# Mid sums of log decays with 128 moving columns, in the chunk sums' banks

### Which function is being tuned?

```python
log_a = jax.nn.log_sigmoid((a_lo @ wa2 + ba).astype(f32)) / GLA_GATE_NORMALIZER
b = jnp.cumsum(log_a, axis=2)          # per chunk
q_dec = q * jnp.exp(b)
k_inv = k * jnp.exp(-b)
k_tail = k * jnp.exp(b_last - b)
scores = jnp.einsum('bnchk,bnshk->bnhcs', q_dec, k_inv)
```

### Which lines change?

The constants `cums` hold two 128x128 blocks: `(s <= t) - mid` and `(s < t) - mid`. The mid sum used column 0 of the second block; now all 128 of its columns move, the product goes to the PSUM place that the chunk sum of the same chunk and feature tile takes later, and column 0 of it is read. As the chunk sums overwrite these places from the first chunk on, TensorE waits for the exponentials of the mid sums ahead of chunk 0 in place of chunk 4.

```diff
-        mids = gla_b[:, 3, 0:NC * GF].rearrange("p (c f) -> p c f", f=GF)
+        mids = cum[:, :, :, 0]
...
                     for f in range(GF):
-                        ins = g_mm(mids[:, c, f:f + 1], la[:, c, f * P:(f + 1) * P], k.const["cums"][:, P:P + 1],
+                        ins = g_mm(cum[:, c, f, :], la[:, c, f * P:(f + 1) * P], k.const["cums"][:, P:2 * P],
                                    start=True, stop=True)
                     if c == NC - 1:
                         ins.then_inc(mid_summed, 1)
 
                 def cums(c):
-                    if c == NC // 2:
+                    if c == 0:
                         pe.wait_ge(raised, 1)
```

### What did one profiled run look like?

The page is one execution under the profiler, slowest core; times in us unless marked ns, Lnnn a source line. Parts: engine busy times, 40 slices in busy tenths (PEclk is TensorE's granted clock), DMA queues, the critical chain, the costliest instruction groups (busy, mean ns, idle before and its releaser), DMA issues. The chain is left out here.

```text
span 726.9 us, 15078 instructions; the slowest of 8 cores (705.9 to 726.9 us)
## 1 busy us (share of the span) xinstructions
PE 668.5 (92%) x6494; PEld 563.4 (78%) x6494; DVE 421.9 (58%) x539; ACT 350.0 (48%) x498; POOL 180.5 (25%) x323
## 2 busy tenths in 40 slices
PE   5998999999999988889999999989998879899994
PEld 4997988877778777669797887968986657688883
DVE  4442003132458475774878878783456745698883
ACT  4525112121444354863666567533335534777772
POOL 1522123411213265425062634606000000000000
PEclk9999579999999999965999999999979999999998
DMA  8514021210111201630002100300316993699980
GB/s 249 172 30 131 14 74 59 76 41 29 34 54 58 63 5 46 176 96 12 5 12 82 57 10 14 129 5 13 117 60 225 317 325 97 249 291 337 342 303 29
DMA packets 33396, 80.68 MB, mean 111 GB/s; under 512 B 19713, under 2 KB 20914, under 8 KB 26546
## 3 DMA queue, kind: packets, MB, share of 16 engines
q1 hardware_dynamic: 33330, 79.72, 34.1%
HBM read 78.14 MB, written 1.57 MB: 110 GB/s over the span
## 5 line engine op out<-in xcount | busy, mean ns | idle before, releaser
L474 PE MATMUL banks<-proj_h_hi,proj_w_hi 128*128 128x512 f32 (+2 forms) x296 | 115.5, 390 | 0.9 <-DVE shared L852 0.9
L664 POOL TENSOR_TENSOR proj_w_lo<-proj_w,proj_w_hi 128x512 fp32r<-128x512 f32 x52 | 69.1, 1350 | 178.9 <-ACT proj_w_hi L534 178.7
L474 PE MATMUL banks<-proj_h_hi,proj_w_lo 128*128 128x512 f32 (+2 forms) x296 | 110.2, 372 | 0.0
L474 PE MATMUL banks<-proj_h_lo,proj_w_hi 128*128 128x512 f32 (+2 forms) x296 | 110.1, 372 | 0.0
L2553 DVE TENSOR_TENSOR tail_w_lo<-ring,tail_w_hi 128x2048 fp32r<-128x2048 f32 x43 | 97.8, 2289 | 19.9 <-ACT tail_w_hi L2471 19.8
L2471 ACT CAST tail_w_hi<-ring 128x2048 fp32r<-128x2048 f32 x43 | 81.8, 1913 | 23.7 <-PE banks L2351 17.0
L534 ACT CAST proj_w_hi<-proj_w 128x512 fp32r<-128x512 f32 x52 | 29.6, 618 | 120.1 <-PE banks L474 110.5
L1862 POOL TENSOR_TENSOR shared<-shared 64x14 f32<-64x14 f32 (+6 forms) x112 | 37.6, 336 | 123.3 <-DMA shared<-raw_blocks 115.3
L474 PEld LDWEIGHTS banks<-proj_h_hi,proj_w_hi 128*128 128x128 f32 x296 | 60.1, 203 | 9.6 <-DVE shared L852 1.1
L474 PEld LDWEIGHTS banks<-proj_h_hi,proj_w_lo 128*128 128x128 f32 x296 | 59.8, 202 | 9.3
L474 PEld LDWEIGHTS banks<-proj_h_lo,proj_w_hi 128*128 128x128 f32 x296 | 60.0, 203 | 7.7 <-issue 0.2
(11 more groups left out here) (408 smaller groups left out, 1561.8 us busy)
## 6 DMA issues: line engine op xcount, KB each, us to landing
ring<-in_units SPq DMA_DIRECT2D x53, 1024.0 KB, 12.1
proj_w<-in_w_in SPq DMA_DIRECT2D x26, 512.0 KB, 3.7
z_rwkv<-in_x SPq DMA_DIRECT2D x8, 512.0 KB, 10.2
mem_early_tok<-in_mem SPq DMA_DIRECT2D x2, 512.0 KB, 5.4
consts<-in_consts SPq DMA_DIRECT2D x1, 514.0 KB, 13.6
raw_blocks<-consts SPq DMA_DIRECT2D x8, 64.0 KB, 2.2
shared<-raw_blocks SPq DMA_DIRECT2D x8, 64.0 KB, 2.2
solved_blocks<-shared SPq DMA_DIRECT2D x8, 64.0 KB, 2.0
```

The costliest lines, as they stand in the source:

```text
L474: mm = nc.tensor.matmul(bank[:, u, h, 0:width], a[:, u, kt, :], b[:, kt, cols], start=(kt == 0 and m == 0), stop=(kt == KD - 1 and m == 2))
L664: nc.gpsimd.tensor_tensor(w_lo[:, n % 2, ks], w[:, n % RAW, ks], w_hi[:, n % 2, ks].bitcast(F32), ALU.subtract).then_inc(w_split, 1)
```

### What were the times without the change?

| what | value |
|---|---|
| time, median of 3 | 723.41 us (723.15 to 726.03) |
| profiled execution, its own time | 728.7 us |
| its span, slowest core (core 0) | 726.9 us |
| spans of the cores | 705.9 to 726.9 us |
| mean granted TensorE clock, core 0 / core 6 | 0.942 / 0.977 |
| PE busy | 668.5 us, 92% |
| DVE, ACT, POOL busy | 421.9, 350.0, 180.5 us |
| DMA | 80.68 MB, mean 111 GB/s |

### Faster or slower?

Run time went down by 1.4%.

| | before | after |
|---|---|---|
| median time | 724.72 us (723.15 to 727.65, 4 runs) | 715.21 us (714.31 to 727.39, 4 runs) |
| profiled execution, span of its slowest core | 726.9 us | 713.4 us |
| spans of the cores | 705.9 to 726.9 us | 698.2 to 713.4 us |

The ratio of the times is 0.986, with a 95% interval of 0.981 to 0.991: about 10 us less (0.014 x 724.7), at most 13.5 and at least 6.8. The 727.39 us is an execution in which one die had cores at a lower granted clock (0.93), and it is left out of the ratio. The mean over the spans of all eight cores fell from 717.6 to 705.5 us.

What follows compares the result with a forecast made beforehand. The prediction took TensorE at granted clock 0.50 to bound the input projection (70 to 113 us). A saving of 11 us on core 0, less a microsecond or so later, gave 723.4 - 10.4 = 713.0 us, range 707 to 720.

Steps and rivals of the forecast that it cites:

- TensorE bounds the stretch, and its low clock is the cost: Input projection, 70 to 113 us: TensorE busy 15.81 of 16.00, 10.00 of 10.00, 4.00 of 4.00 us, at clock 0.50.
- The wider matmuls cost nothing: Mid sums: weight load sets the step; at low clock four one-column products take 0.71 us, four 128-column ones 0.70 us.
- Dense work brings the clock back in 4 to 7 us after the sums begin, near 76 us: Input projection: clock back near 76 us in place of 100; 24 us shrink to about 13, saving 11 us on core 0.
- The clock fell after the 2.9 us wait for the log decays, and the one-column sums then kept it low: Input projection, core 0: clock falls to 0.50 after the wait, stays low through mid sums and 128-column products until about 100 us.
- Narrow tiles keep the full clock once they have it: 128-column products in the input projection: core 6 does 70 matmuls in 10 us against 48, with no idle TensorE.
- Most of the saving reaches the end, less a microsecond or so: Later stages also keep TensorE busy, so most saving reaches the end, less a microsecond or so for later clock falls.
- The way to end slower: Clock recovers early, but a narrow stretch or later stages lose it for 25 us: about 727 us; slower given chance 0.05.

### Why was the prediction right?

The main cause of the measured gain is the granted clock between 70 and 100 us. With the mid sums at 128 moving columns, a core spends 3.0 us at 0.50 there in the mean (0 to 3.4), where it spent 26.9 us (13.7 to 30.7) with one column. Half of the difference is 12 us, and the last chunk sum starts 11.8 us earlier (111.4 to 99.6 us). The time fell by 1.4% (interval 0.9 to 1.9), about 10 us. With only the columns put back to one, new PSUM places and new wait kept, the clock was low for 27 to 31 us on every core and the time was that of the kernel before (ratio 1.003, interval 0.997 to 1.008). So the wider products are what keeps the low clock short.

Point by point:

- **TensorE bounds the stretch, and its low clock is the cost.** Right: with the clock up early, TensorE is still busy for all of the 27 us from 71 to 98 us on every core. No other engine's wait came up, and the earlier wait for the exponentials cost nothing, as predicted.
- **The wider matmuls cost nothing.** Right at both clocks. Four products hold TensorE for 0.71 us with 128 columns and with one at the low clock, and for 0.36 us (128 columns) and 0.37 us (one) at the full one.
- **Dense work brings the clock back in 4 to 7 us after the sums begin, near 76 us.** Right in kind, but the estimate was too late: on the seven cores where it fell it was back at 72.6 to 74.8 us, 3.0 to 4.8 us after the sums began, and on one it never fell. That is part of why the local gain on core 0 was 12.6 us (112.6 to 100.0 us), not the 11 predicted. With all one-column sums moved behind the wide products, the wide ones alone brought the clock back at 73.3 to 75.9 us on the four cores where it had fallen.
- **The clock fell after the 2.9 us wait for the log decays, and the one-column sums then kept it low.** This is only part of it. In the kernel before it fell within 0.9 us before and 2.4 us after the end of the wait. But with one column and the wait cut to 0.2 us, by issuing the sums behind the last four contraction steps, it still fell on 6 of 16 core records, at 72.5 to 76.9 us. With the wait kept and all 32 one-column products issued in one burst of 3.5 us, a fall followed the burst on 8 of 8 cores. So falls also come with these sums, without a long wait ahead.
- **Narrow tiles keep the full clock once they have it.** Right for the changed kernel: all eight cores hold it through them. After the burst of one-column products they did not keep it on any core, and on 3 of 16 records with the sums behind the last four steps the fall came 1.1 to 1.3 us into them. The evidence for this step was read too simply: core 6's 70 matmuls in 10 us against 48 on core 0 compare unlike work, as core 6 is in wide products again from 89.92 us on. One narrow product takes 0.11 us at the full clock there and 0.21 us at the low one on core 0.
- **Most of the saving reaches the end, less a microsecond or so.** Right in the mean over the cores: the time from the last chunk sum to the end was 606.2 us before and 605.9 us after. On single cores it moved by 12 us down to 8 us up, as later falls of the clock (295 to 345 us) land differently: the slowest core of the kernel after spent 23.9 us at the low clock from 305 us on. So the slowest core, the metric, hides or adds some microseconds of a gain that every core has. The forecast was 713.0 us and the median came to 715.2 us. That the forecast saving (10.4 us) and the measured one (9.5 us between the medians) lie so close is partly luck: the local saving was larger than forecast (11.8 us in the mean, 12.6 on core 0, against 11), and less of it reached the slowest core (some 2 us were lost, against 0.6).
- **The way to end slower**, a second loss of the clock in the narrow or later stages, giving 727 us, did not come about in the changed kernel's narrow stretch. With all one-column products in one burst it did, for 10 to 14 us; that run was still 0.8% faster than the kernel before.

The Trainium skill's page "TensorE: Matmul & The Clock Gate" says, in the section "What's actually happening", that the throttled state is the default and activity releases it. The traces agree for the wide products, with 3.4 us of low clock under them and the 128-column sums. They do not for the narrow tiles: in the kernel before, core 0 was busy for 10.00 of 10.00 us with them (86 to 96 us) and stayed at 0.50. Its section "HAM oscillation — how this bites in real kernels" puts the loss on idle gaps between groups of matmuls. A gap was there too, the 2.9 us wait, and yet the low clock that followed came without one: core 0 stayed at 0.50 from 70 to 86 us with TensorE counted busy for 15.81 of 16.00 us, a third of it on products with one column (0.71 of each 2.14 us). With 128 columns in their place, and the same wait, it was at 0.50 for 3.4 us.

### What carries over to other kernels?

Where the granted clock is low though TensorE counts as busy, look for products with few moving columns among the wide ones. Four of them took the same time with 1, 64 or 128 columns (0.36 to 0.37 us at the full clock), and in a block of 32 one-column products the weight loads were busy for 3.49 of 3.49 us. Where weight loads set the step like this, more columns, if the operand and PSUM have room, are free and may bring the clock back. Judge such a change on every core and by the start of one instruction at the end of the stretch, since the slowest core's total moves by several microseconds with falls of the clock elsewhere.

### What did the runs show of the hardware?

- Busy time and the granted clock can part: 3.5 us of one-column products, without a gap, were followed by a fall on eight of eight cores, 0.2 to 1.7 us after their end.
- Narrow tiles (128 columns) held the full clock on eight of eight cores after the change, but were not seen to bring it back. In the kernel before, core 0 ran them for 10 us at 0.50. On the seven cores that ran them so, the clock was back only 2.2 to 5.2 us after wide products had begun again.
- A wait of 2.9 us did not always lower the clock. It did not on one of eight cores after the change, nor on four of eight when wide products without one-column ones followed it.
- With 64 moving columns in place of 128, in one execution, the clock came back as soon on most cores (3.4 us on six, 6.8 us on one, no fall on one). Between 1 and 64 columns nothing was tried.
